# Scores from 64-row products in the two row halves of TensorE, expert weights fetched during the selection, a new order in the last head

## The chip, the cores and the metric

One core of a Trainium2 chip runs the whole kernel. The metric is the device time of the run in microseconds: 3378.23 as the median of three runs (3377.21 to 3379.72). One more execution was recorded by the profiler. It took 3377.59, and 3375.9 of it lie between its first and last instruction; all rows below are from that execution.

## What is computed

One layer of a diffusion backbone over 2048 sample tokens and 128 prompt tokens of width 1024. Cut to what the change touches:

```python
# per head (6), two branches of 64 columns; 256 cached keys and 2048 own keys
s = einsum('bqhnd,bkhnd->bnhqk', q, k) / 8          # n = 0, 1
a = softmax(s, axis=-1)
a = a[:, 0] - lam * a[:, 1]                         # differential attention
o = einsum('bhqk,bkhv->bqhv', a, v)
...
# experts: each of 16 takes its best 256 sample and 16 prompt tokens
gates, idx = top_k(softmax(h2 @ w_router).T, cap)
hid = silu(h2[idx] @ w_gate) * (h2[idx] @ w_up)
out[idx] += (hid @ w_down) * gates
```

## The kernel before

The kernel has four stages, each a block in which every engine has its own instruction list, with semaphores between them: heads (`stage_heads`), output projection with router (`stage_output`), selection of the tokens of each expert (`stage_select`), and experts (`stage_experts`).

**Numbers in two parts.** Matmuls take 32-bit values in a reduced form. Where that isn't enough, a value is split into a high part (the value cast to the reduced form) and a low part (the rest). In `parts` each of the four vectors of a token (two queries, two keys of 64 columns) lies as 64 high and 64 low columns. `turn_kq` transposes this, so that queries and keys stand with their high parts on partitions 0 to 63 and the low parts on 64 to 127. The queries go to device memory and come back twice (`load_queries`): as they are, and with the halves swapped. One matmul of 128 rows with the first form gives high by high plus low by low, one with the second form gives the two mixed products. `scores` (L683 to L726) adds both in PSUM for each bank of 512 keys.

**A step of the heads.** Heads run one after the other, each in 17 steps (`run_steps`: some written out, the others a loop of pairs). A step handles three things at once: the scores and exponentials of tile i of this head, the rest of the attention of tile i - 1, and the projection of q, k and v of tile i for the next head. For each of two branches c the 2304 keys are two groups, (0, 1024) and (1024, 2304); head 6 has three, (0, 1024), (1024, 2048), (2048, 2304). Of each group TensorE makes the scores, VectorE the maximum (`maximum`), of both groups the negated maximum (`negate`), then ScalarE the exponentials (`exps`), which free the banks. With both branches done, VectorE makes the coefficient (`coefficient`) and mixes the two in five pieces (`mix`, one of two blocks of 128 keys, four of four). TensorE transposes each piece (`turn`), ScalarE copies four of them out and VectorE one (`copy_turned`), and TensorE multiplies them with the values (`weighted`). VectorE scales the result (`evacuate`), it is normalized, transposed by `turn_out` and split by `split_out`.

TensorE's order in heads 1 to 5 is written out in `body` and `attention_back`: scores c = 0 with `turn(0)` inside, `turn(1)`, `weighted(0)`, `turn(2)`, `weighted(1)`, `turn(3)`, `weighted(2)`, `turn(4)`, `weighted(3)`, `weighted(4)`, scores c = 1, half of the projection, `turn_kq`, `turn_out`, the other half. VectorE's is the coefficient, two mixes, the first maximum, three mixes, the second maximum, then the same for c = 1 without mixes. Head 6 has no projection and its own order, `late_body` on each engine (L944, L1209, L1628): the last two `weighted` of a tile come after the next tile's first scores, and between lie the modulation's matmuls for the later stages.

**Selection and experts.** `stage_select` finds each expert's threshold in ten rounds: VectorE counts the affinities above a bound (L2139), TensorE judges (L2233), VectorE takes the next digit. Thereafter ranks give each token its place in an expert's list. GpSimd only sets constants up, ScalarE copies three transposes, SyncE does nothing.

`stage_experts` then starts: SyncE loads a row block, two gate rows and the weights in slabs of 1 MB through a ring of four (`e_raw`), ScalarE casts a slab's high part, VectorE subtracts the low one into a ring of three (`e_w`). For the first expert VectorE compares all slots with the places (`one_hot`), TensorE makes the token list of it (`make_list`), VectorE reads it, GpSimd gathers 256 rows by indirect DMA, TensorE picks the prompt rows (`pick`) and transposes the gathered rows (`turn`), ScalarE and VectorE split these, and the first matmul (L2449) can run. All other experts prepare the next list and gather while the current one is multiplied.

Of the kernel before, what the change touches and what calls it, by code (L numbers as in the profile page):

```python
# [20 lines left out]
F32 = mybir.dt.float32  # L21
# [51 lines left out]
class Slot:  # L73
# [3 lines left out]
    def __init__(self, h, i, j=None, odd=0, first=None):  # L77
# [4 lines left out]
        self.prev_par = 1 - self.par if ref or h >= 2 else 0  # L82
        self.zero = j is None and i == 0
# [90 lines left out]
def stage_heads(nc, g, io, outs, held):  # L174
# [4 lines left out]
    TGROUPS = [[0, 1]] + [list(range(b, b + 4)) for b in range(2, BLOCKS, 4)]  # L179
# [4 lines left out]
    with ExitStack() as ctx:  # L184
# [234 lines left out]
        def _(sp):  # L419
# [4 lines left out]
            def load_queries(t, prior):  # L424

                if t.front == "sample":
# [243 lines left out]

        def act_copies(s):
            return {"sample": ACT_COPIES, "prompt": 1, None: 0}[s.back]
# [9 lines left out]
        def _(pe):  # L682
            def scores(s, c):  # L683
# [13 lines left out]
                for n, (lo, hi) in enumerate(groups_of(s)):  # L697
# [14 lines left out]
                    for first, last in parts_of:  # L712
# [33 lines left out]
            def weighted(s, n):  # L746
# [197 lines left out]
            def late_body(s):  # L944
# [87 lines left out]
        def _(act):  # L1032
# [55 lines left out]
            def copy_past(s):  # L1088
# [3 lines left out]
                nc.scalar.copy(kT[:, s.h % 2, :, 0:PAST], ps_t[:, 0, :].rearrange("p (c n) -> p c n", c=2)  # L1092
# [64 lines left out]
            def copy_kq(s):  # L1157
# [3 lines left out]
                nc.scalar.copy(kT[:, 0, :, PAST + P * (s.i - 1):PAST + P * s.i],  # L1161
# [47 lines left out]
            def late_body(s):  # L1209
# [7 lines left out]
                for n in range(ACT_COPIES):  # L1217
                    copy_turned(s, n)
                exps(s, 1)
# [69 lines left out]
        def _(pool):  # L1289
# [30 lines left out]
            def low_kq(s):  # L1320
# [3 lines left out]
                nc.gpsimd.tensor_tensor(parts[:, :, 1, :].bitcast(F32R), rot[:], parts[:, :, 0, :],  # L1324
# [53 lines left out]
        def _(dve):  # L1378
# [56 lines left out]
            def copy_past(s):  # L1435
                dve.wait_ge(past_ready, s.h + 1)
                nc.vector.tensor_copy(kT[:, s.h % 2, :, 0:PAST], ps_t[:, 0, :].rearrange("p (c n) -> p c n", c=2)
                                      ).then_inc(past_copied, 1)

            def copy_kq(s):  # L1440
# [3 lines left out]
                else:  # L1444
# [4 lines left out]
                    kdst = kT[:, s.h % 2, :, bass.ds(PAST + P * (s.i - 1), P)]  # L1449
# [579 lines left out]
def stage_select(nc, g, held):  # L2029
# [4 lines left out]
    with ExitStack() as ctx:  # L2034
# [38 lines left out]
        step, ranks, iotas, vals = sem("sel_step"), sem("ranks"), sem("iotas"), sem("vals_made")  # L2073
# [8 lines left out]
        @block.gpsimd  # L2082
        def _(pool):
            nc.gpsimd.iota(lane[:], [[1, P]], base=P, channel_multiplier=-1).then_inc(made_lanes, 1)
            nc.gpsimd.iota(offset[:, 0:1], [[0, 1]], base=0, channel_multiplier=1).then_inc(made_lanes, 1)
            for n, value in enumerate((1.0, float(RATIO))):
                nc.gpsimd.memset(ones[:, n, :], value).then_inc(set_up, 1)
            pool.wait_ge(set_up, 2)
            for n in range(2):
                nc.gpsimd.affine_select(out=tri[:, n, :], in_=ones[:, n, :], compare_op=ALU.is_gt, fill=0.0, base=0,  # L2090
                                        pattern=[[1, P]], channel_multiplier=-1).then_inc(tri_made, 1)
# [673 lines left out]
```

## Time and profile before

| | |
|---|---|
| median of three runs | 3378.23 us |
| the profiled execution, and its span | 3377.59 us, 3375.9 us |
| TensorE busy | 3178.2 us (94%) |
| VectorE busy | 2266.6 us (67%) |
| ScalarE busy | 1625.8 us (48%) |
| GpSimd busy | 629.2 us (19%) |
| score matmuls (L724), busy | 469.8 us in 1920 |
| maxima (L1406), busy | 520.7 us in 428 |
| products with the values (L762), busy | 471.1 us in 3456 |
| experts' first matmul | 2113.85 us from the span's start |

A profile's busy time is the union of an engine's instructions; those of matmuls overlap, so the mean length of one is longer than the distance between two. A row of the timeline has the start, the time from the first to the last end, engine, line and form, a count where equal instructions were merged, and in brackets the idle time before it with what ended it. PEld is TensorE's loading of weights.

### The profile page before, as it was taken

How to read it: one execution, taken by the hardware profiler on the slowest of the kernel's cores; microseconds unless marked ns; L12 is line 12 of the kernel's file. 1: busy time of each engine (PE TensorE's matmuls, PEld its weight loads, DVE VectorE, ACT ScalarE, POOL GpSimd, SP SyncE). 2: the span in 40 equal slices, each digit the busy share in tenths (PEclk: the TensorE clock that was granted, in tenths of full speed). 3: DMA queues.
4: the chain of work that ended last, by engine and by line, in shares of the span. 5: the costliest groups of instructions: out<-in, count | busy, mean ns of one | idle time of the engine just before them, and what ended most of it. 6: DMA issues, size and time to landing. Idle time of an engine off the chain costs nothing. (4 is left out here: it accounts for less than half of the span.)

```text
span 3375.9 us, 69515 instructions
## 1 busy us (share of the span) xinstructions
PE 3178.2 (94%) x23550; PEld 2970.1 (88%) x23550; DVE 2266.6 (67%) x3792; ACT 1625.8 (48%) x3586; POOL 629.2 (19%) x854
## 2 busy tenths in 40 slices
PE   6989999999999999998988993999999999999998
PEld 4979989989988998997766882999999999999998
DVE  4878878878877887877874447555565555555553
ACT  4646656656656665665542111444444344444442
POOL 2532323232233223231000000000100000000001
PEclk9989999999999999999998995999999999999999
DMA  8654343344334334332316542556666666566553
GB/s 292 241 172 132 111 142 121 115 131 135 115 115 146 115 121 148 122 112 93 107 59 246 196 170 90 191 183 185 186 194 191 192 193 191 184 190 187 184 186 102
DMA packets 373846, 530.68 MB, mean 157 GB/s; under 512 B 29658, under 2 KB 321754, under 8 KB 358490
## 3 DMA queue, kind: packets, MB, share of 16 engines
q1 hardware_dynamic: 363996, 494.52, 44.8%
q0 software_dynamic: 9728, 34.61, 4.5%
q8 instruction: 67, 1.10, 0.1%
q14 instruction: 55, 0.45, 0.0%
HBM read 439.10 MB, written 89.16 MB: 156 GB/s over the span
## 5 line engine op out<-in xcount | busy, mean ns | idle before, releaser
L2449 PE MATMUL ps_gu<-xT,e_w 128*128 128x272 f32 x6144 | 788.3, 290 | 3.9 <-DVE xT L2624 3.9
L2449 PEld LDWEIGHTS ps_gu<-xT,e_w 128*128 128x128 f32 x6144 | 778.8, 189 | 4.5 <-issue 4.3
L2613 DVE TENSOR_TENSOR e_w<-e_raw,e_w 128x2048 fp32r<-128x2048 f32 x192 | 440.0, 2291 | 419.1 <-ACT e_w L2521 419.1
L1054 ACT ACTIVATE e<-ps_s,negm 128x1024 f32<-128x1024 f32 (+2 forms) x416 | 474.0, 1146 | 252.8 <-DVE negm L1414 252.8
L1406 DVE TENSOR_REDUCE mx<-ps_s 128x1 f32<-128x1024 f32 (+3 forms) x428 | 520.7, 1233 | 70.1 <-PE ps_s L724 69.6
L762 PE MATMUL ps_m<-v,aT 128*128 128x128 f32 x3456 | 471.1, 279 | 6.4 <-ACT aT L1040 3.8
L724 PE MATMUL ps_s<-kT,qT 128*128 128x512 f32 (+1 forms) x1920 | 469.8, 385 | 7.4 <-ACT e L1054 6.8
L762 PEld LDWEIGHTS ps_m<-v,aT 128*128 128x128 f32 x3456 | 420.7, 191 | 34.6 <-issue 14.5
L724 PEld LDWEIGHTS ps_s<-kT,qT 128*128 128x128 f32 x1920 | 347.7, 191 | 77.3 <-ACT e L1054 14.9
L2468 PE MATMUL ps_gu<-hid,e_w 128*128 128x272 f32 x3072 | 412.3, 291 | 0.0
L792 PE MATMUL ps_m<-w,hT 128*128 128x384 f32 x2040 | 391.3, 339 | 3.9 <-DVE o L1464 3.9
L2468 PEld LDWEIGHTS ps_gu<-hid,e_w 128*128 128x128 f32 x3072 | 392.5, 188 | 0.0
L2521 ACT CAST e_w<-e_raw 128x2048 fp32r<-128x2048 f32 x192 | 365.5, 1904 | 3.0 <-DMA e_raw<-w_up 2.5
L792 PEld LDWEIGHTS ps_m<-w,hT 128*128 128x128 f32 x2040 | 348.6, 188 | 5.4 <-issue 5.4
L1399 DVE SCALAR_TENSOR_TENSOR e<-e,coef 128x512 f32<-128x512 f32 (+1 forms) x480 | 309.9, 694 | 3.4
L1040 ACT COPY aT<-ps_t 128x512 f32<-128x512 f32 (+2 forms) x390 | 203.4, 531 | 214.9 <-PE ps_t L743 214.9
L743 PE MATMUL ps_t<-ident,e 128*128 128x128 f32 x1728 | 270.2, 276 | 17.4 <-DVE e L1399 15.6
L743 PEld LDWEIGHTS ps_t<-ident,e 128*128 128x128 f32 x1728 | 199.5, 141 | 48.6 <-DVE e L1399 35.4
L1922 PE MATMUL ps_y<-wo,cat_o 128*128 128x512 f32 x816 | 199.2, 401 | 18.8 <-DMA cat_o<-cat_d 16.6
L1922 PEld LDWEIGHTS ps_y<-wo,cat_o 128*128 128x128 f32 x816 | 153.9, 192 | 51.8 <-DMA cat_o<-cat_d 17.0
L1293 POOL TENSOR_TENSOR r<-ms,nhalf 128x4 f32<-128x4 f32 x102 | 109.6, 1074 | 473.4 <-ACT ms L1066 473.4
L2550 ACT CAST hid<-e_h 128x544 fp32r<-128x544 f32 x64 | 41.5, 648 | 316.7 <-DVE e_h L2656 316.7
(296 smaller groups left out, 3276.7 us busy)
## 6 DMA issues: line engine op xcount, KB each, us to landing
hT<-hT_d SPq DMA_DIRECT2D x85, 1024.0 KB, 5.3
e_raw<-w_gate SPq DMA_DIRECT2D x64, 1024.0 KB, 5.0
e_raw<-w_up SPq DMA_DIRECT2D x64, 1024.0 KB, 5.0
e_raw<-w_down SPq DMA_DIRECT2D x64, 1024.0 KB, 5.7
tab<-tabs_d SPq DMA_DIRECT2D x85, 256.0 KB, 2.7
hT_d<-hT SPq DMA_DIRECT2D x17, 1024.0 KB, 4.0
cat_o<-cat_d SPq DMA_DIRECT2D x17, 1024.0 KB, 6.1
w_lent<-w_ada SPq DMA_DIRECT2D x16, 1024.0 KB, 5.3
```

What stands on the lines that cost most here:

```text
L724: mm = nc.tensor.matmul(ps_s[:, at + x - lo:at + y - lo], lhs, keys, start=(half == 0), stop=(half == 1))
L743: mm = nc.tensor.transpose(ps_t[:, n % 2, m * P:m * P + P], src[:, b * P:b * P + P], g.ident[:])
L762: mm = nc.tensor.matmul(ps_m[:, 0:P], aT[:, n % 2, m * P:m * P + P], vals, start=(b == 0), stop=(b == last))
L792: mm = nc.tensor.matmul(projected(s), hT[:, s.par, a, k, :], w[:, s.h % 2, b, k, :], start=(k == 0 and a + b == 0), stop=(k == KD - 1 and ...
L1054: nc.scalar.activation(out, src, ACT.Exp, bias=negm[:, s.par, c:c + 1], scale=HD ** -0.5, accum_out=acc).then_inc(exp_done.sem, 1)
L1399: nc.vector.scalar_tensor_tensor(a, b, coef[:], a, ALU.mult, ALU.add).then_inc(mixed.sem, 1)
L1406: nc.vector.tensor_reduce(mx[:, c, n:n + 1], ps_s[:, at:at + hi - lo], AX, ALU.max).then_inc(mx_part.sem, 1)
L1922: mm = nc.tensor.matmul(ps_y[:, par, half, :], cat[:, par, k, a, :], w[:, b, k, 512 * half:512 * half + 512], start=(k == 0 and a + b == 0 ...
L2449: mm = nc.tensor.matmul(ps_gu[:, 2 * (s % 2) + f, 0:SLOTS], w_view(s, a)[:, k, f * P:f * P + P], xT[:, b, k, :], start=(k == 0 and a + b = ...
L2468: mm = nc.tensor.matmul(ps_gu[:, 2 * (d % 2) + f, 0:SLOTS], w_view(s, a)[:, k, f * P:f * P + P], hid[:, b, k, :], start=(k == 0 and a + b ...
L2521: nc.scalar.copy(w[:, s % RING, 0, :], raw[:, s % RAW, :]).then_inc(w_hi, 1)
L2613: nc.vector.tensor_tensor(w[:, s % RING, 1, :], raw[:, s % RAW, :], w[:, s % RING, 0, :].bitcast(F32), ALU.subtract).then_inc(w_lo, 1)
```

## The change

**Scores.** For a pair of banks (1024 keys) of a sample tile, four matmuls stay, but in another form: two of 128 rows make the mixed products, two of 64 rows make high by high; the product of the low parts is left out for these keys. The two 64-row matmuls use rows 0 to 63 for the first bank of the pair and rows 64 to 127 for the second. For that, keys and queries of odd tiles are stored with the low part above the high one (`odd_tile`), the keys of even tiles fill even banks and those of odd tiles odd ones (`key_columns`, `keys_of_bank`), the 256 cached keys move to the end, the values are read in the matching order (`v_block`), and the two forms of the queries are put so that the first always has high above low. The last 256 keys keep their two 128-row matmuls.

**Head 6.** `turn(2)` stands before `weighted(1)`, `turn_out` before `weighted(2)`; on ScalarE the copy of the last piece comes after the first exponential of the second branch.

**Selection and experts.** SyncE loads the first four slabs, the row block and the gate rows during the selection. ScalarE casts the first three slabs there, and GpSimd makes their low parts, in quarters of 512 columns, each pair of quarters released at the end of a round from the second on. In the experts' stage the first expert's one-hot is 16 comparisons with a scalar for each partition instead of one with a broadcast operand, and SyncE's next slabs wait until the first gather has landed.

```diff
         self.prev_par = 1 - self.par if ref or h >= 2 else 0
...
-    TGROUPS = [[0, 1]] + [list(range(b, b + 4)) for b in range(2, BLOCKS, 4)]
+    SBLOCKS = T // P
+    TGROUPS = [[SBLOCKS, SBLOCKS + 1]] + [list(range(b, b + 4)) for b in range(0, SBLOCKS, 4)]
...
-                    sp.dma_start(qT[:, t.par, 0:2 * P].bitcast(F32), turned).then_inc(qT_in[t.par].sem, 16)
+                    same = qT[:, t.par, 2 * P * t.i_mod:2 * P * t.i_mod + 2 * P]
+                    swap = qT[:, t.par, 2 * P * (1 - t.i_mod):2 * P * (1 - t.i_mod) + 2 * P]
+                    sp.dma_start(same.bitcast(F32), turned).then_inc(qT_in[t.par].sem, 16)
                     for a in range(2):
-                        sp.dma_start(qT[HD * a:HD * a + HD, t.par, 2 * P:4 * P].bitcast(F32),
+                        sp.dma_start(swap[HD * a:HD * a + HD].bitcast(F32),
                                      turned[HD - HD * a:P - HD * a]).then_inc(qT_in[t.par].sem, 16)
...
+        def odd_tile(s):
+            return 1 if not s.zero and s.i_mod == 0 else 0
+
+        def key_columns(s):
+            return T // 2 * odd_tile(s) + (s.i - 1 - odd_tile(s)) * (P // 2)
+
+        def keys_of_bank(k):
+            return T if k == 4 else T // 2 * (k % 2) + 512 * (k // 2)
+
+        def v_block(b):
+            if b >= SBLOCKS:
+                return b - SBLOCKS
+            k = b // 4
+            return NPAST + 2 * (4 * (k // 2) + b % 4) + k % 2
+
...
+                        if s.front == "sample" and last - first == 1024:
+                            banks = (first // 512, first // 512 + 1)
+                            for u, k in enumerate(banks):
+                                x = keys_of_bank(k)
+                                mm = nc.tensor.matmul(ps_s[:, 512 * k:512 * k + 512],
+                                                      stationary[:, (2 * (1 - u) + c) * P:(2 * (1 - u) + c + 1) * P],
+                                                      kT[:, head % 2, c, x:x + 512], start=True, stop=False)
+                            for u, k in enumerate(banks):
+                                x = keys_of_bank(k)
+                                rows_ = slice(HD * u, HD * u + HD)
+                                mm = nc.tensor.matmul(ps_s[:, 512 * k:512 * k + 512],
+                                                      stationary[rows_, (2 * u + c) * P:(2 * u + c + 1) * P],
+                                                      kT[rows_, head % 2, c, x:x + 512], start=False, stop=True)
+                            continue
...
-                    vals = v[:, head % 2, b, :] if s.back == "sample" else vp[:, head % 2, :]
-                    last = BLOCKS - 1 if s.back == "sample" else 0
-                    mm = nc.tensor.matmul(ps_m[:, 0:P], aT[:, n % 2, m * P:m * P + P], vals, start=(b == 0),
-                                          stop=(b == last))
+                    vals = v[:, head % 2, v_block(b), :] if s.back == "sample" else vp[:, head % 2, :]
+                    last = 4 if s.back == "sample" else 0
+                    mm = nc.tensor.matmul(ps_m[:, 0:P], aT[:, n % 2, m * P:m * P + P], vals, start=(n == m == 0),
+                                          stop=(n == last and m == len(blocks) - 1))
...
                 turn(s, 1)
                 scores(s, 1)
                 weighted(s, 0)
+                turn(s, 2)
                 weighted(s, 1)
-                turn(s, 2)
                 turn(s, 3)
-                weighted(s, 2)
                 if late(p):
                     mx_part.wait(pe, s, 2 * len(groups_of(s)))
                     turn_out(p)
+                weighted(s, 2)
                 turn(s, 4)
...
-                nc.scalar.copy(parts[:, :, 0, :].bitcast(F32R), rot[:]).then_inc(hi_done.sem, 1)
+                nc.scalar.copy(parts[:, :, odd_tile(s), :].bitcast(F32R), rot[:]).then_inc(hi_done.sem, 1)
...
-                for n in range(ACT_COPIES):
+                for n in range(ACT_COPIES - 1):
                     copy_turned(s, n)
-                exps(s, 1)
+                exps(s, 1, slice(0, 1))
+                copy_turned(s, ACT_COPIES - 1)
+                exps(s, 1, slice(1, None))
...
+RAW, RING, EARLY = 4, 3, 3
...
+        @block.sync
+        def _(sp):
+            for s in range(RAW):
+                sp.dma_start(g.raw[:, s, :].rearrange("p (k n) -> p k n", n=256), slab_source(io, 0, s)
+                             ).then_inc(g.raw_in[s], 16)
+            sp.dma_start(g.h2p[:], g.h2[NS * P:NT * P, :]).then_inc(g.h2p_in, 16)
+            sp.dma_start(g.gate2[:, 0, :], g.mod[0, 5 * D:6 * D].partition_broadcast(P)).then_inc(g.gate2_in, 16)
+            sp.dma_start(g.gate2[:, 1, :], g.mod[1, 5 * D:6 * D].partition_broadcast(P)).then_inc(g.gate2_in, 16)
...
+                if r >= 1:
+                    round_steps.append(made[0])
+            g.round_steps = round_steps
...
+            for s in range(EARLY):
+                pool.wait_ge(g.w_hi, s + 1)
+                for n in range(4):
+                    if n % 2 == 0:
+                        pool.wait_ge(step, g.round_steps[2 * s + n // 2])
+                    sl = slice(512 * n, 512 * n + 512)
+                    nc.gpsimd.tensor_tensor(g.ew[:, s, 1, sl], g.raw[:, s, sl], g.ew[:, s, 0, sl].bitcast(F32),
+                                            ALU.subtract).then_inc(low_part, 1)
+                pool.wait_ge(low_part, 4 * s + 4)
+                pool.sem_inc(g.w_lo, 1)
...
+            for s in range(EARLY):
+                act.wait_ge(g.raw_in[s], 16)
+                nc.scalar.copy(g.ew[:, s, 0, :], g.raw[:, s, :]).then_inc(g.w_hi, 1)
...
-                for s in range(SLABS):
+                for s in range(0 if before else RAW, SLABS):
+                    if not before and s == RAW:
+                        sp.wait_ge(gathered, 32)
...
+                if isinstance(e, int) and e == 0 and s < EARLY:
+                    return
...
+            def first_hot():
+
+                for t in range(NS):
+                    ins = nc.vector.tensor_scalar(hot[:, t, :], g.slots[:], place_0[:, t:t + 1], None, ALU.is_equal)
+                ins.then_inc(hot_done, 1)
+                nc.vector.tensor_tensor(hot_p[:], g.slots[:, 0:CAPP], g.place[:, NS, 0:1].broadcast_to([P, CAPP]),
+                                        ALU.is_equal).then_inc(hot_done, 1)
...
-            dve.wait_ge(found_set, 1)
-            one_hot(0)
+            nc.vector.tensor_copy(place_0[:], g.place[:, 0:NS, 0]).then_inc(found_set, 1)
+            nc.vector.tensor_copy(vcur[:], g.vals[:, :, 0, :]).then_inc(hot_done, 1)
+            dve.wait_ge(found_set, 2)
+            first_hot()
```

## Rows read from the trace of the kernel before

**Rows 1.** most of heads 2 to 5: busy time by engine, granted clock, DMA

```profile
485.00:1455.00 970.00, 948.05 (x6243) 864.28 (x6243) 771.41 (x1585) 601.94 (x1654) 291.00 (x442) 1.00 0.41 127
```

**Rows 2.** waits in the same stretch: total us, times, longest

```profile
PEld ps_t L743 <- DVE e L1399: 18.0, 54, 0.6
```

**Rows 3.** timeline of one tile of head 3: start us, us, engine, instruction, idle before

```profile
902.32 0.19 ACT L1054 ACTIVATION_READ_ACCUMULATOR e<-ps_s,negm 128x1 f32 x1
902.60 2.01 PE L724 MATMUL ps_s<-kT,qT 128*128 128x512 f32 x8
905.39 2.07 DVE L1399 SCALAR_TENSOR_TENSOR e<-e,coef 128x512 f32<-128x512 f32 x3
906.19 0.66 PE L743 MATMUL ps_t<-ident,e 128*128 128x128 f32 x4
911.29 2.31 PE L724 MATMUL ps_s<-kT,qT 128*128 128x512 f32 x10
912.50 1.23 DVE L1406 TENSOR_REDUCE mx<-ps_s 128x1 f32<-128x1024 f32 x1 [0.57 <-PE ps_s L724]
917.91 0.20 ACT L1054 ACTIVATION_READ_ACCUMULATOR e<-ps_s,negm 128x1 f32 x1
```

**Rows 4.** TensorE's groups by shape, whole span: busy us, mean ns

```profile
L724 PE MATMUL ps_s<-kT,qT 128*128 128x512 f32 x1536 | 405.9, 406 | 7.4 <-ACT e L1054 6.8
L841 PE MATMUL ps_s<-hT_lent,cosp 128*32 128x512 f32 x16 | 1.9, 598 | 0.0
```

**Rows 5.** chain that ended last, at an expert's list: start us, us, what

```profile
2146.05 0.81 PE ps_x L2396 x32
2146.85 0.10 PE ps_x L2398
```

**Rows 6.** timeline of two tiles of head 6

```profile
1575.78 2.69 DVE L1406 TENSOR_REDUCE mx<-ps_s 128x1 f32<-128x1024 f32 x3 [0.19 <-PE ps_s L724]
1582.94 2.69 DVE L1406 TENSOR_REDUCE mx<-ps_s 128x1 f32<-128x1024 f32 x3 [0.28 <-PE ps_s L724]
1585.85 0.15 DVE L1414 TENSOR_SCALAR negm<-mxc 128x1 f32<-128x1 f32 x1
1586.83 1.13 ACT L1054 ACTIVATE e<-ps_s,negm 128x1024 f32<-128x1024 f32 x1
1587.91 0.35 DVE L1480 TENSOR_SCALAR cat_h<-ps_s,sg 128x128 fp32r<-128x128 f32 x1 [1.03 <-PE ps_s L833]
1589.33 2.69 DVE L1406 TENSOR_REDUCE mx<-ps_s 128x1 f32<-128x1024 f32 x3
```

**Rows 7.** timeline of the experts' start

```profile
2090.44 4.42 DVE L2577 TENSOR_TENSOR hot<-slots,place 128x4096 bf16<-128x4096 bf16 x1
2096.18 5.02 PE L2409 MATMUL ps_d<-hot_all,h_prompt 128*128 128x256 f32 x12
2098.52 0.96 POOL L2358 DMA_INDIRECT xg<-h_d,i_next  x1 [0.30 <-issue]
2106.79 3.14 PE L2422 MATMUL ps_gu<-ident,xg 128*128 128x128 f32 x16 [4.74 <-DMA xg<-h_d,i_next]
2113.85 8.37 PE L2449 MATMUL ps_gu<-xT,e_w 128*128 128x272 f32 x51 [3.92 <-DVE xT L2624]
```

**Rows 8.** timeline of the selection's set-up and of one round

```profile
2040.01 1.59 DVE L2123 TENSOR_SCALAR offset<-offset 128x1 uint32<-128x1 uint32 x1
...
2050.88 2.35 DVE L2139 TENSOR_SCALAR_CACHE_REDUCE passing<-affT,bound 128x2048 bf16<-128x2048 f32 x1
2053.73 0.15 DVE L2144 TENSOR_SCALAR offset<-offset 128x1 uint32<-128x1 uint32 x1
2054.62 2.35 DVE L2139 TENSOR_SCALAR_CACHE_REDUCE passing<-affT,bound 128x2048 bf16<-128x2048 f32 x1
```

**Rows 9.** GpSimd's groups, whole span: busy us, mean ns

```profile
L1304 POOL TENSOR_TENSOR cosp<-qkn,tab 128x256 f32<-128x256 f32 x102 | 74.5, 730 | 452.2 <-DVE qkn L1427 452.2
```

**Rows 10.** DMA issues by line: count, KB each, median us to landing

```profile
xg<-h_d,i_next POOLq DMA_INDIRECT x32, 5.1
```

More of the change, by code:

```diff
@@ L1091, in copy_past @@
                     act.wait_ge(pool_saved[0], LATE_SAVED)
-                nc.scalar.copy(kT[:, s.h % 2, :, 0:PAST], ps_t[:, 0, :].rearrange("p (c n) -> p c n", c=2)
+                nc.scalar.copy(kT[:, s.h % 2, :, T:KEYS], ps_t[:, 0, :].rearrange("p (c n) -> p c n", c=2)
                                ).then_inc(past_copied, 1)
@@ L1160, in copy_kq @@
                 nc.scalar.copy(qT_out[:, s.par, :], ps_t[:, 1, 0:2 * P]).then_inc(kq_copied.sem, 1)
-                nc.scalar.copy(kT[:, 0, :, PAST + P * (s.i - 1):PAST + P * s.i],
+                nc.scalar.copy(kT[:, 0, :, key_columns(s):key_columns(s) + P],
                                ps_t[:, 1, 2 * P:4 * P].rearrange("p (c n) -> p c n", c=2)).then_inc(kq_copied.sem, 1)
@@ L2026, in _, with open_weights, slab_source, stage_select @@
             run_tiles(pool, body)
-def stage_select(nc, g, held):
+RAW, RING, EARLY = 4, 3, 3
+def open_weights(nc, g, ctx):
+    g.raw = ctx.enter_context(nc.sbuf_tensor("e_raw", [P, RAW, 2048], F32))
+    g.ew = ctx.enter_context(nc.sbuf_tensor("e_w", [P, RING, 2, 2048], F32R))
+    g.h2p = ctx.enter_context(nc.sbuf_tensor("h2_prompt", [P, D], F32))
+    g.gate2 = ctx.enter_context(nc.sbuf_tensor("gate2", [P, 2, D], F32))
+    g.raw_in = [ctx.enter_context(nc.semaphore(f"raw_in{q}")) for q in range(RAW)]
+    g.w_hi, g.w_lo, g.h2p_in, g.gate2_in = (
+        ctx.enter_context(nc.semaphore(n)) for n in ("e_whi", "e_wlo", "h2p_in", "gate2_in"))
+def slab_source(io, e, s):
+    name, q = ("w_down", s - 8) if s >= 8 else ("w_gate" if s % 2 == 0 else "w_up", s // 2)
+    src = io[name][0].rearrange("e (k p) n -> e p k n", p=P)
+    return src[bass.ds(e, 1), :, :, 256 * q:256 * q + 256].rearrange("o p k n -> (o p) k n")
+def stage_select(nc, g, io, held):
     ROUNDS, STEPS = 10, 8
@@ L2191, in _ @@
             g.sel_steps = (wide_done, masks_done, sel_done)
+        @block.gpsimd
+        def _(pool):
+            nc.gpsimd.iota(lane[:], [[1, P]], base=P, channel_multiplier=-1).then_inc(made_lanes, 1)
+            nc.gpsimd.iota(offset[:, 0:1], [[0, 1]], base=0, channel_multiplier=1).then_inc(made_lanes, 1)
+            for n, value in enumerate((1.0, float(RATIO))):
+                nc.gpsimd.memset(ones[:, n, :], value).then_inc(set_up, 1)
+            pool.wait_ge(set_up, 2)
+            for n in range(2):
+                nc.gpsimd.affine_select(out=tri[:, n, :], in_=ones[:, n, :], compare_op=ALU.is_gt, fill=0.0, base=0,
+                                        pattern=[[1, P]], channel_multiplier=-1).then_inc(tri_made, 1)
+            nc.gpsimd.iota(g.slots[:], [[1, CAP]], base=1, channel_multiplier=0,
+                           allow_small_or_imprecise_dtypes=True).then_inc(iotas, 1)
+            nc.gpsimd.iota(g.vals[:, :, :, 0], [[0, NT], [0, NE]], base=0, channel_multiplier=1,
+                           allow_small_or_imprecise_dtypes=True).then_inc(iotas, 1)
+            nc.gpsimd.iota(g.vals[:, :, :, 1], [[1, NT], [0, NE]], base=0, channel_multiplier=0,
+                           allow_small_or_imprecise_dtypes=True).then_inc(iotas, 1)
+            nc.gpsimd.memset(g.tile_off[:], 0.0).then_inc(iotas, 1)
+            pool.wait_ge(iotas, 4)
+            nc.gpsimd.memset(g.tile_off[:, 0:1], float(T)).then_inc(iotas, 1)
+            clear_spent(pool, spent)
+            for s in range(EARLY):
[8 more added lines that the diff above has]
+                pool.sem_inc(g.w_lo, 1)
         @block.scalar
@@ L2286, in stage_experts @@
         ps_x = ctx.enter_context(nc.psum_tensor("ps_x", [P, 512], F32))
-        raw_in = [sem(f"raw_in{q}") for q in range(RAW)]
-        w_hi, w_lo, slab_done = sem("e_whi"), sem("e_wlo"), sem("slab_done")
-        gate2_in = sem("gate2_in")
+        raw_in, w_hi, w_lo, h2p_in, gate2_in = g.raw_in, g.w_hi, g.w_lo, g.h2p_in, g.gate2_in
+        sems.extend(raw_in + [w_hi, w_lo, h2p_in, gate2_in])
+        slab_done = sem("slab_done")
         moved, hot_done, listed, found_done, idx_done, gs1, gs2 = (
@@ L2518, in split @@
                 wait_positive(act, raw_in[s % RAW], 16 * (3 * e + s // RAW + 1))
-                if not (isinstance(e, int) and e == 0 and s < RING):
-                    wait_read(act, e, s - RING)
+                wait_read(act, e, s - RING)
                 nc.scalar.copy(w[:, s % RING, 0, :], raw[:, s % RAW, :]).then_inc(w_hi, 1)
@@ L2563, in _ @@
                 picked(p)
-            for s in range(2):
-                split(0, s, True)
             place_prompt(0)
@@ L2607, in split @@
             def split(e, s, more):
+                if isinstance(e, int) and e == 0 and s < EARLY:
+                    return
                 if s >= SLABS:
@@ L2673, in _ @@
                 picked(p)
-            for s in range(2):
-                split(0, s, True)
             for p in range(PAIRS):
```

52 lines of the change are left out of this document (13 added, 39 removed).

## The prediction

> **What bounds the kernel now.** I read the page's engine shares first, then the busy times of a long stretch, the waits, one tile of the timeline, and last the three places the change touches. TensorE is at 98% of its time over most of heads 2 to 5 and at full granted clock [rows 1], which alone would say: every matmul taken away is time. The waits say otherwise. In the same stretch (970 us, some 62 tiles of 15.6 us) the transposes of `turn` wait 54 times on VectorE's `mix`, 18.0 us [rows 2], while VectorE in its turn waits 0.57 us for the scores [rows 3]. A TensorE that waits once in nearly every tile isn't the bound by itself: a ring through three engines is.
>
> One tile of head 3 shows the ring [rows 3]. ScalarE's last exponential of the tile before ends at 902.51. VectorE then makes the coefficient, two mixes, the first maximum and, by 906.08, its third mix (3.57 us). TensorE's `turn(2)` starts 0.11 later and TensorE works without a gap to its second scores at 911.29 (5.10). VectorE's maximum starts 1.21 after that, and the two maxima, the negation and the exponentials take 5.61, to 918.11. The sum is 15.60 us, the period, so nothing outside this ring is late by more than its slack. On TensorE the ring runs only from `turn(2)` to the first group of the second scores. The scores `c = 0`, the rest of the scores `c = 1`, both projection halves and the transposes of q and k lie beside it.
>
> Behind the heads, the selection stage is VectorE rounds with TensorE nearly idle, and the experts' first matmul comes at 2113.85, after a one-hot from 2090.44, a gather issued by 2099.48, and transposes that waited 4.74 us for the gather [rows 7]. The 16 experts after that are TensorE without gaps and are untouched.
>
> **The change part by part: 64-row products.** A 512-column score matmul takes 0.23 us: eight in 2.01 us, the last 0.41 of its own [rows 3, 4], so (2.01 - 0.406)/7. Each set of 1024 keys had four; now two full ones and two of 64 rows in different row halves. If the two run together the set costs three, and a tile (two branches, two sets each) loses four: 0.92 us of TensorE, over 80 tiles of heads 1 to 5 and 16 of head 6 about 88 us. That they can run together no row shows directly. The nearest: the modulation's matmuls on 32-column strips, sixteen of 598 ns in 1.9 us [rows 4], that is five at a time. I take it for row halves as well.
>
> What lies on the path is one set of the four, the first of `c = 1`. The two sets of `c = 0` only make TensorE arrive 0.46 us earlier at `turn(2)`, where it already waits for the mix; the second set of `c = 1` is finished while VectorE reduces the first. So the ring loses 0.23 us, less what it costs to go from 128 to 64 rows within that set. No row shows this; the nearest is the prompt's list, a matmul of 16 columns between full ones: it takes 0.10 us from start to start, against 0.81/32 = 0.025 for its neighbours [rows 5], so 0.075 for two changes, 0.04 for one. From below the price is 0 (then the ring gains 0.23). From above, a weight load no longer hidden under the matmul before costs about what stands between a matmul's 0.41 own duration and its 0.23 spacing, 0.18 [rows 3, 4], which leaves the ring 0.05. I take 0.06, near the row: 0.17 us a tile, on the 15 tiles of each of heads 1 to 5 that run the whole ring (75): 12.5 us, with ends 4 and 17. The other switches, seven a tile, fall into TensorE's slack: 0.33 it waits now and 0.69 that it gains beside the ring, enough up to 0.14 a switch.
>
> The Trainium skill (TensorEngine Tiling (Array Packing), Key Properties) says that changing the tiling mode, not merely the tile, drains TensorE. It gives no gain here but names the mechanism of the first rival; by my 0.04 the trace makes the drain small for column strips, and no row shows it for rows.
>
> Storing odd keys low above high, the new column order of the keys and the past's place at the end change addresses only: as many casts, copies, transposes and loads as before, and `mix(0)`, `turn(0)` still take two blocks. I cost them at nothing; a slower address calculation would sit on VectorE's queue, which waits on TensorE later in each tile anyway [rows 3].
>
> **Head 6 in its new order.** Its tile takes 13.55 us (maximum to maximum, 1575.78 to 1589.33) [rows 6]. The negation of `c = 1` ends at 1586.00, but the exponentials start at 1586.83, since ScalarE is at the copies of `turn(2)` and `turn(3)`. The transpose of the output stands behind `weighted(2)`, and VectorE waits 1.03 us for it, until 1587.91. Afterwards the copy of `turn(2)` lies before the negation and the first exponential comes at once, so the next scores no longer wait for ScalarE but for TensorE's own order: from the negation 0.35 to `turn_out`, 0.1, eight products 0.9, four transposes 0.45, then scores (0.69 with 0.06 for the switch) and 0.35 to the maximum, 2.9 to 2.95 against 3.33 now. That is 0.38; the 0.28 us that the maximum of `c = 1` waits for scores [rows 6] shrinks by 0.17. So 0.55 x 15 = 8.2 us. From below 0 (TensorE waits for the norm instead of hiding it), from above VectorE's two waits gone, 1.3 x 15 = 19.
>
> **Selection.** ScalarE's three casts and the DMAs lie under rounds in which both are idle. GpSimd gets twelve subtractions of 512 columns; one of 256 takes 0.73 [rows 9], so 1.46 each, a pair 2.9 in a round of 3.74 [rows 8], released at the round's start. VectorE's scalar operation on `offset` stretched to 1.59 us under GpSimd's setup work, against 0.15 in a quiet round [rows 8]: the same operation comes 2.85 us after the round's start, as the pair ends. At most six rounds by 0.3, and a first pair out of step 1 more: between 0 and 2.8 us lost, I take 0.5.
>
> **The experts' start.** Before: 2113.85. (1) The one-hot of 4.42 becomes 16 scalar comparisons; the price of one lies between 0.15, the quiet scalar operation [rows 8], and 4.42/16 = 0.28, plus the start of each: 2.4 to 5.4, I take 2.4; the list is ready 2 us earlier. (2) The gather no longer shares the DMA engines with four megabytes of weights. Its second issue ends about 2097.4; it landed 7.3 us after that before (to 2106.79), takes 5.1 from issue beside the experts' loads [rows 10], and can't land before its own issue ends, 0.96. I take 3.5 from issue, 2100. (3) TensorE has the sixteen picks first, 5.02 for twelve [rows 7] and 1.0 for the rest, from 2094.6: also 2100.6. (4) Transposes 3.14 [rows 7], then the last copy and subtraction 1.3 and a start of 0.25: first matmul at 2105.3. That is 8.5 us, between 4.0 (slow comparisons and a gather of 5.1) and 9.7. All three slabs are then split, and the fourth is needed only three slabs later.
>
> In a sentence apart: by the Trainium skill (VectorE: DVE Perf Modes, The perf-mode tier table) a bf16 scalar operation on SBUF runs at four times the rate and a two-tensor one at twice; an estimate from its 693 ns for 2048 elements makes the comparisons about 2 us. The trace disagrees on the second half, 4.42 us for 4096 elements is the plain rate.
>
> **Sum.** 12.5 + 8.2 + 8.5 - 0.5 = 28.7 us off the profiled execution's own 3377.59 (span 3375.9), 3348.9. That execution lies 0.6 below the median of the runs, 3378.23, so the median comes out at 3349.5.
>
> **Rivals.** *First, the halves don't overlap, or switching is dear (slower).* Place: TensorE's stream in the score sets. If the two 64-row matmuls run one after the other, a set costs four as before plus two switches, eight a tile. With 0.33 us of slack it turns into a loss in the heads from 0.04 a switch, and for the whole kernel from about 0.07, where 75 x (0.56 - 0.33) outweighs the 14 us of the other parts (head 6 without its 0.17, 5.7, and 8.0). At 0.12: 75 x 0.63 = 47, 3377.6 + 47 - 14 = 3411; at 0.18 3447. For it: no row shows row halves. Against: the column strips and the cheap 16-column matmul [rows 4, 5].
>
> *Second, TensorE is the bound after all.* If VectorE's chain moves up with TensorE, all four matmuls count: 75 x (0.92 - 8 x 0.04) = 45 to 69, with the other parts 3377.6 - 61 or - 85, 3293 to 3317, say 3305. For it 98% [rows 1]; against it the waits [rows 2] and the ring that closes to the hundredth.
>
> *Third, the switch eats the ring's 0.23*, at 0.18 to 0.25 with overlap: nothing from heads 1 to 5, the rest as forecast: 3377.6 - 14 = 3364.
>
> **How the numbers follow.** Forecast 0.54 (its own range 3338 to 3359), first rival 0.14, second 0.12, third 0.20. A measurement of this kernel can tell 0.2%, 6.8 us, from no change. Below 3371.5 lie the forecast, the second and nearly all of the third: 0.84. Within 0.2%: the third's tail and the cheap end of the first, 0.05. Slower: 0.11. The range runs from 3312, inside the second rival, to 3385, inside the first; about one in ten is left out on either side.
>
> **What would show it.** Right: the 64-row matmuls of a pair start within some 0.1 us of each other; the tile of head 3 has 15.4 us, and the wait of `turn` on the mix grows to about 0.8 a tile; head 6 has 13.0; the experts' first matmul comes 8 us earlier after the last place; rounds stay 3.74. Wrong: pairs 0.2 us apart and a tile of 15.7 or more (first rival); a tile of 14.9 and no waits on the mix (second); a tile still at 15.6 with waits of 0.6 or more (third); rounds over 4 us or a gather that still lands 7 us after its issue would break the last two parts.

## The result, and the profile after

The changed kernel is slower: 3396.5 us as the median of five runs (3394.7 to 3398.7), beside 3378.6 for the kernel before in five runs on the same chip; the ratio is 1.0052, its 95% interval 1.0039 to 1.0066. The forecast was 3349.5, with a range up to 3385. Of its terms, the experts' start came out near (9.2 us for 8.5), and the selection lost nothing where 0.5 was taken. Head 6 gave 2.9 of its 8.2 us. The 64-row products, meant to bring 12.5 us in heads 1 to 5, lost time instead: over the whole kernel they cost 32 to 35 us (e1 and e2 below).

In the changed kernel's file `scores` has its full products at L742, the 64-row products at L748 and the last 256 keys at L757; `turn` is L776, `mix` L1434, `maximum` L1441. First the busy times of the stretch of [rows 1] (columns: stretch; its length; busy time and count of TensorE, weight loads, VectorE, ScalarE, GpSimd; granted clock; DMA share; GB/s):

```profile
485.00:1455.00 970.00, 953.67 (x6084) 784.38 (x6083) 754.71 (x1544) 584.27 (x1610) 284.88 (x434) 0.99 0.40 124
```

and the waits in it (total us, times, longest):

```profile
PEld ps_s L748 <- issue: 84.7, 232, 0.5
PEld ps_s L742 <- issue: 26.1, 108, 0.2
DVE mx L1441 <- PE ps_s L757: 14.4, 58, 0.5
PEld ps_t L776 <- DVE e L1434: 3.6, 8, 0.6
```

TensorE is busy 5.6 us longer than in [rows 1], and VectorE works 17 us less in the same 970: fewer tiles pass. The wait that showed the ring, `turn` on the mix with 18.0 us in 54 waits [rows 2], has shrunk to 3.6 in 8. TensorE no longer arrives early; it has become the bound. A new wait stands on the other side: the second maximum waits for the scores of the last 256 keys, 58 times. And weight loads that follow a change between 128 and 64 rows sit idle before they start, most of all those of the 64-row products.

The timeline of the second branch's scores in a tile of head 3, which answers to the last two starts of [rows 3], shows one such change after the other:

```profile
914.29 0.71 PE L742 MATMUL ps_s<-kT,qT 128*128 128x512 f32 x2
914.93 0.19 PEld L748 LDWEIGHTS ps_s<-kT,qT 64*128 64x128 f32 x2 [0.36 <-issue]
914.93 0.51 PE L748 MATMUL ps_s<-kT,qT 64*128 64x512 f32 x2
915.37 0.73 PE L742 MATMUL ps_s<-kT,qT 128*128 128x512 f32 x2
915.48 1.23 DVE L1441 TENSOR_REDUCE mx<-ps_s 128x1 f32<-128x1024 f32 x1 [0.56 <-PE ps_s L748]
916.03 0.50 PE L748 MATMUL ps_s<-kT,qT 64*128 64x512 f32 x2
917.00 1.49 DVE L1441 TENSOR_REDUCE mx<-ps_s 128x1 f32<-128x1280 f32 x1 [0.23 <-PE ps_s L757]
```

Two full products start 0.23 apart, so the pair could start 0.46 after the first of them; it starts 0.66 after (915.37 to 916.03), 0.20 late. The two of a pair do run together: both lie in 0.50 us, about the length of one, and the page's group says the same for all 768:

```profile
L748 PE MATMUL ps_s<-kT,qT 64*128 64x512 f32 x768 | 192.8, 499 | 0.0
```

192.8 us of busy time over 384 pairs is 0.50 a pair, with a mean of 0.499 for one matmul. From the pair to the next full product it takes 0.44 (914.93 to 915.37) where 0.23 would do: 0.21 late again. A set of 1024 keys takes 1.08 us (914.29 to 915.37). With four full products it took 4 x 0.23 = 0.92. The overlap gains 0.23, the two changes lose 0.4.

Head 6 in its new order, answering to [rows 6]:

```profile
1594.63 2.74 DVE L1441 TENSOR_REDUCE mx<-ps_s 128x1 f32<-128x1024 f32 x3 [0.21 <-PE ps_s L748]
1601.94 2.69 DVE L1441 TENSOR_REDUCE mx<-ps_s 128x1 f32<-128x1024 f32 x3 [0.27 <-PE ps_s L748]
1604.85 0.15 DVE L1449 TENSOR_SCALAR negm<-mxc 128x1 f32<-128x1 f32 x1
1605.04 1.11 ACT L1087 ACTIVATE e<-ps_s,negm 128x1024 f32<-128x1024 f32 x1
1605.80 0.34 DVE L1515 TENSOR_SCALAR cat_h<-ps_s,sg 128x128 fp32r<-128x128 f32 x1
1607.99 2.69 DVE L1441 TENSOR_REDUCE mx<-ps_s 128x1 f32<-128x1024 f32 x3 [0.19 <-PE ps_s L748]
```

The exponentials now follow the negation at once, and the split of the output no longer waits 1.03 us. The tile has 13.36 us (1594.63 to 1607.99) against 13.55, not the 13.0 forecast.

The experts' start, answering to [rows 7], with a pair of GpSimd's subtractions in a selection round, answering to [rows 8, 9]:

```profile
2084.89 2.35 DVE L2184 TENSOR_SCALAR_CACHE_REDUCE passing<-affT,bound 128x2048 bf16<-128x2048 f32 x1
2084.94 2.49 POOL L2267 TENSOR_TENSOR e_w<-e_raw,e_w 128x512 fp32r<-128x512 f32 x2 [1.17 <-DVE cand L2196]
2087.75 0.15 DVE L2189 TENSOR_SCALAR offset<-offset 128x1 uint32<-128x1 uint32 x1
2088.63 2.34 DVE L2184 TENSOR_SCALAR_CACHE_REDUCE passing<-affT,bound 128x2048 bf16<-128x2048 f32 x1
...
2119.87 0.17 DVE L2236 SCALAR_TENSOR_TENSOR place<-ps_rp,sel 128x16 bf16<-128x16 f32 x1
2120.81 3.22 DVE L2660 TENSOR_SCALAR hot<-slots,place 128x256 bf16<-128x256 bf16 x16
2125.22 4.49 PE L2483 MATMUL ps_d<-hot_all,h_prompt 128*128 128x256 f32 x12
2127.56 0.96 POOL L2432 DMA_INDIRECT xg<-h_d,i_next  x1 [0.30 <-issue]
2133.15 1.97 PE L2496 MATMUL ps_gu<-ident,xg 128*128 128x128 f32 x16 [2.58 <-DMA xg<-h_d,i_next]
2137.21 5.02 PE L2523 MATMUL ps_gu<-xT,e_w 128*128 128x272 f32 x38 [2.09 <-DVE xT L2707]
```

A round still takes 3.74 us (2084.89 to 2088.63), and the scalar operation on `offset` still 0.15: GpSimd's pair is done by then. From the end of the last place (2120.04) to the first expert matmul it is 17.2 us; it was 24.1 (from 2089.77).

### The profile page after: what moved, and what is told of

It is laid out like the page before. It is cut to its first block and busy times, and to the rows that moved or that the text cites. A ratio compares the mean times of both kernels' runs of the same rounds, so it can differ in the third digit from the quotient of the medians.

```text
span 3397.0 us, 69563 instructions
## 1 busy us (share of the span) xinstructions
PE 3218.3 (95%) x23550; PEld 2870.6 (85%) x23550; DVE 2265.8 (67%) x3805; ACT 1627.5 (48%) x3586; POOL 643.1 (19%) x866
## 5 line engine op out<-in xcount | busy, mean ns | idle before, releaser
L2696 DVE TENSOR_TENSOR e_w<-e_raw,e_w 128x2048 fp32r<-128x2048 f32 x189 | 433.1, 2292 | 416.0 <-ACT e_w L2596 416.0
L1441 DVE TENSOR_REDUCE mx<-ps_s 128x1 f32<-128x1024 f32 (+3 forms) x428 | 522.8, 1234 | 87.3 <-PE ps_s L748 64.2
L1434 DVE SCALAR_TENSOR_TENSOR e<-e,coef 128x512 f32<-128x512 f32 (+1 forms) x480 | 309.6, 692 | 3.4
L776 PE MATMUL ps_t<-ident,e 128*128 128x128 f32 x1728 | 276.1, 278 | 9.5 <-DVE e L1434 8.1
L742 PE MATMUL ps_s<-kT,qT 128*128 128x512 f32 x768 | 274.1, 438 | 5.9 <-ACT e L1087 5.5
L776 PEld LDWEIGHTS ps_t<-ident,e 128*128 128x128 f32 x1728 | 197.4, 142 | 37.6 <-issue 19.5
L748 PE MATMUL ps_s<-kT,qT 64*128 64x512 f32 x768 | 192.8, 499 | 0.0
```

The costliest lines, as they stand in the source:

```text
L742: mm = nc.tensor.matmul(ps_s[:, 512 * k:512 * k + 512], stationary[:, (2 * (1 - u) + c) * P:(2 * (1 - u) + c + 1) * P], kT[:, head % 2, c, ...
L776: mm = nc.tensor.transpose(ps_t[:, n % 2, m * P:m * P + P], src[:, b * P:b * P + P], g.ident[:])
L1434: nc.vector.scalar_tensor_tensor(a, b, coef[:], a, ALU.mult, ALU.add).then_inc(mixed.sem, 1)
L1441: nc.vector.tensor_reduce(mx[:, c, n:n + 1], ps_s[:, at:at + hi - lo], AX, ALU.max).then_inc(mx_part.sem, 1)
L2696: nc.vector.tensor_tensor(w[:, s % RING, 1, :], raw[:, s % RAW, :], w[:, s % RING, 0, :].bitcast(F32), ALU.subtract).then_inc(w_lo, 1)
```

## The experiments

Theory T1: the pairs overlap, but each change between 128-row and 64-row matmuls costs TensorE about 0.2 us; with eight of them a tile TensorE becomes the bound. The rivals put the loss on the key layout, the order of head 6, the number of 64-row matmuls, or a missing overlap. All ratios below are against the kernel before, timed beside each run on the same chip: 3378.6 for the changed kernel, 3381.0 for e1 to e4, 3380.1 for e5 to e7. The tile of head 3 and of head 6 is the distance from one coefficient to the next in the timeline; tiles alternate between two lengths.

| kernel | median, us | ratio, 95% interval | head 3, us | head 6, us |
|---|---|---|---|---|
| before | | | 15.60, 15.80 | 13.56, 13.44 |
| changed | 3396.5 | 1.0039 to 1.0066 | 15.90, 16.22 | 13.36, 13.26 |
| e1_full_rows | 3364.2 | 0.9943 to 0.9971 | 15.60, 15.80 | 13.22, 13.12 |
| e2_scores_only | 3415.6 | 1.0092 to 1.0123 | 15.90, 16.22 | 14.03, 13.93 |
| e3_fewer_switches | 3359.8 | 0.9925 to 0.9953 | 15.57, 15.78 | 13.16, 13.07 |
| e4_same_half | 3485.2 | 1.0289 to 1.0321 | 16.75, 17.15 | 14.29, 14.20 |
| e5_more_switches | 3653.4 | 1.0784 to 1.0817 | 18.32, 18.74 | 15.88, 15.80 |
| e6_cross_only | 3318.7 | 0.9801 to 0.9831 | 15.13, 15.34 | 12.58, 12.40 |
| e7_prefetch_only | 3370.8 | 0.9958 to 0.9983 | 15.60, 15.80 | 13.56, 13.44 |

**e1_full_rows.** The pair on all rows, everything else kept:

```diff
-                                rows_ = slice(HD * u, HD * u + HD)
+                                rows_ = slice(0, P)
```

> The changed kernel with both matmuls of a pair on all 128 rows (four full products a set again, as before the change); key layout, head-6 order and the experts' prefetch stay. Theory T1 (each change between 128-row and 64-row matmuls costs TensorE about 0.2 us, eight a tile, so TensorE became the bound): the head-3 tile goes back to 15.6 us, the median to the kernel before less 9.2 (experts' start, as read from the trace after) less 5.7 (head 6 without its share of the shorter sets): 3363 to 3365. Rival R-b (the loss sits in the new key columns, the moved past block or the head-6 order): stays within 8 us of the changed kernel, 3388 or more.

Measured 3364.2. The waits of TensorE on the mix in the same stretch are back as well:

```profile
PEld ps_t L776 <- DVE e L1434: 17.0, 50, 0.6
DVE mx L1441 <- PE ps_s L757: 1.1, 4, 0.3
```

The tiles are those of the kernel before to the hundredth, with the new key columns and the past moved to the end: the layout costs nothing, the whole loss sits in the 64-row pairs, and R-b falls.

**e2_scores_only.** The reverse: the kernel before with the first part of the change alone. The diff against the changed kernel puts back `late_body` on TensorE and ScalarE and the whole of `stage_select` and `stage_experts` of before.

> The kernel before with the 64-row scores and the key layout they need, and nothing else (old order of head 6, no prefetch). T1: the changed kernel's time plus what the other two parts gained, 9.2 and 5.7: 3408 to 3413, the head-3 tile at 16.1. R-b (the head-6 order or the prefetch did the damage): below 3390.

Measured 3415.6, 34.7 above the kernel before (the forecast interval missed by 2.6). e1 gained 16.8, the changed kernel lost 17.9: 34.7 - 16.8 = 17.9, so the parts add up, as closely as medians can show it that were taken beside 3378.6 and beside 3381.0.

**e3_fewer_switches.** The same matmuls in another order: in the second set of a branch the pair comes first, next to the pair of the first set.

```diff
-                            for u, k in enumerate(banks):
-                                ...
-                                                      kT[:, head % 2, c, x:x + 512], start=True, stop=False)
-                            for u, k in enumerate(banks):
-                                ...
-                                                      kT[rows_, head % 2, c, x:x + 512], start=False, stop=True)
+                            flip = first == 1024
+                            for part in ((1, 0) if flip else (0, 1)):
+                                if part == 0:
+                                    for u, k in enumerate(banks):
+                                        ...
+                                                              kT[:, head % 2, c, x:x + 512], start=not flip, stop=flip)
+                                else:
+                                    for u, k in enumerate(banks):
+                                        ...
+                                                              kT[rows_, head % 2, c, x:x + 512], start=flip, stop=not flip)
```

> The changed kernel, but the second set of each branch starts with its 64-row pair and ends with its two full products, so that the pairs of both sets stand side by side: two changes of mode a branch in place of four, the same matmuls. T1 (price on the change of mode): TensorE has 0.8 us less a tile, the tile falls to the old ring, 15.6, head 6 by another 0.2 to 0.4: 3352 to 3362. Rival R-c (price on each 64-row matmul, 0.1 us, however they are ordered): within 5 us of the changed kernel.

Measured 3359.8. The timeline of the same two sets shows four 64-row products without a change between them:

```profile
911.84 0.30 PEld L752 LDWEIGHTS ps_s<-kT,qT 64*128 64x128 f32 x4 [0.36 <-issue]
911.84 0.73 PE L752 MATMUL ps_s<-kT,qT 64*128 64x512 f32 x4
912.50 0.30 PEld L745 LDWEIGHTS ps_s<-kT,qT 128*128 128x128 f32 x2 [0.37 <-issue]
912.50 0.74 PE L745 MATMUL ps_s<-kT,qT 128*128 128x512 f32 x2
```

Two pairs and one change take 0.66 (911.84 to 912.50): 0.23 a pair and 0.20 for the change. The price is on the change, not on a 64-row matmul, and R-c falls. With four changes a tile TensorE has its slack again and the ring sets the time (`turn` waits on the mix 58 times in the stretch of [rows 1], 22.2 us); it is shorter by 0.02 to 0.03, which is 0.23 gained less 0.20 for the one change that lies on the ring. This version is faster than both kernels: 0.6%, or 21.1 us, under the one before. But 16.8 of these are there without the pairs (e1); the pairs themselves, in this order, add 4.3.

**e4_same_half.** Both matmuls of a pair on the same row half. The second one then multiplies low parts by low parts, so the high-by-high product of the odd banks is left out:

```diff
-                                rows_ = slice(HD * u, HD * u + HD)
+                                rows_ = slice(0, HD)
```

> The changed kernel with both matmuls of a pair on rows 0 to 63 (the second one's product is of other parts, so the scores of odd banks are not the reference's). T1 with overlap by row halves: the pair runs one after the other, 0.23 to 0.4 us more a set, four sets a tile, and TensorE is the bound: 0.9 to 1.6 us a tile over 75 tiles and more in head 6, 3470 to 3540. Rival R-a (the halves do not run together; a 64-row matmul is merely as quick as it shows): no change, 3394 to 3399.

Measured 3485.2, 88.7 above the changed kernel.

```profile
932.97 0.73 PE L748 MATMUL ps_s<-kT,qT 64*128 64x512 f32 x2
933.63 0.74 PE L742 MATMUL ps_s<-kT,qT 128*128 128x512 f32 x2
934.29 0.73 PE L748 MATMUL ps_s<-kT,qT 64*128 64x512 f32 x2
934.95 0.50 PE L757 MATMUL ps_s<-kT,qT 128*128 128x256 f32 x2
```

The pair now takes 0.73 where it took 0.50, and 0.66 to the next product instead of 0.43: the second matmul runs after the first, 0.23 later. Separate row halves are what makes them overlap; R-a falls. The tile grows by 0.85 to 0.93, about four times 0.23, as it must where TensorE is the bound.

**e5_more_switches.** Each full product followed by its 64-row product, four changes a set:

```diff
                             for u, k in enumerate(banks):
                                 x = keys_of_bank(k)
                                 ...
                                                       kT[:, head % 2, c, x:x + 512], start=True, stop=False)
-                            for u, k in enumerate(banks):
-                                x = keys_of_bank(k)
                                 rows_ = slice(HD * u, HD * u + HD)
                                 ...
                                                       kT[rows_, head % 2, c, x:x + 512], start=False, stop=True)
```

> The changed kernel with the same sixteen score matmuls, but each bank's full product followed at once by its 64-row product: four changes of mode a set in place of two, and no two 64-row matmuls side by side. T1 (0.2 us a change): a set takes 4 x 0.23 + 4 x 0.2 = 1.7 us against 1.08, four sets a tile, so 2.5 us a tile over 75 tiles of heads 1 to 5 and 15 of head 6: 3396.5 + 225 = about 3620; head-3 tile at 18.5. Rival R-d (the price is paid once for a set, whatever changes in it; only the overlap is lost, 0.23 a set as in the run with both products on one row half): 3480.

Measured 3653.4; the tile has 18.32 and 18.74, as T1 said, and R-d falls.

```profile
930.13 0.49 PE L746 MATMUL ps_s<-kT,qT 64*128 64x512 f32 x1
930.55 0.50 PE L743 MATMUL ps_s<-kT,qT 128*128 128x512 f32 x1
930.98 0.50 PE L746 MATMUL ps_s<-kT,qT 64*128 64x512 f32 x1
931.41 0.50 PE L743 MATMUL ps_s<-kT,qT 128*128 128x512 f32 x1
```

Every product starts 0.42 to 0.43 after the one before, 0.20 more than the 0.23 without a change, in either direction. About 20 of the 33 us over the expected 3620 lie in some ten tiles that take 1 to 2.5 us more than their like; the last section shows what the clock does in such a place. The rest was not traced.

**e6_cross_only.** The pair left out, and with it the high-by-high part of the scores of 2048 keys:

```diff
-                                                      kT[:, head % 2, c, x:x + 512], start=True, stop=False)
-                            for u, k in enumerate(banks):
-                                ...
-                                                      kT[rows_, head % 2, c, x:x + 512], start=False, stop=True)
+                                                      kT[:, head % 2, c, x:x + 512], start=True, stop=True)
```

> The changed kernel without the 64-row products: each set of 1024 keys has its two full products alone, so the high-by-high part of the scores is left out. Theory T2 (once nothing is paid for the mode, the ring through VectorE and ScalarE is the bound, and only the first set of the second branch counts): against the kernel with four full products, 0.46 us a tile over 75 tiles, and as much in head 6: 3364 - 41 = 3323, tiles of 15.15 and 15.35, TensorE waiting for the mix. Rival R-e (TensorE is the bound by itself, all four sets count): 1.84 us a tile, 3364 - 165 = 3199, tiles of 13.9.

Measured 3318.7, tiles of 15.13 and 15.34, within 0.02 of the ring less 0.46; R-e falls. TensorE lost four times 0.46 us a tile and only one of the four shows. So it is right that, with nothing paid for the mode, the ring is the bound and only the first set of the second branch counts.

**e7_prefetch_only.** e1 with the old order of head 6 on TensorE and ScalarE, which leaves the key layout and the experts' prefetch:

```diff
-                turn(s, 2)
                 weighted(s, 1)
+                turn(s, 2)
                 turn(s, 3)
+                weighted(s, 2)
                 if late(p):
                     mx_part.wait(pe, s, 2 * len(groups_of(s)))
                     turn_out(p)
-                weighted(s, 2)
                 turn(s, 4)
...
-                for n in range(ACT_COPIES - 1):
+                for n in range(ACT_COPIES):
                     copy_turned(s, n)
-                exps(s, 1, slice(0, 1))
-                copy_turned(s, ACT_COPIES - 1)
-                exps(s, 1, slice(1, None))
+                exps(s, 1)
```

> The changed kernel with full products in place of the pairs and the old order of head 6: what is left of the change is the key layout and the prefetch of the experts' weights. By the trace after, the prefetch is worth 9.2 us and the layout nothing: 3378.6 to 3381 (the kernel before) less 9.2, 3369 to 3372, head-6 tiles at 13.5 as before. Rival: the head-6 order was worth nothing and the prefetch all of the 16.8 us by which the kernel with full products and both parts beat the one before: 3364.

Measured 3370.8, 9.3 below the kernel before. The order of head 6 is then worth 3370.8 - 3364.2 = 6.6 by the medians with full products. Its timeline shows 0.33 a tile, 5 us over 15 tiles; the runs of either kernel spread over 3 to 5 us, so the trace is the better figure.

## Why the prediction was wrong

**The step that failed** is the price of a change between 128 and 64 rows: taken as 0.06 us, bounded by 0 and 0.18, measured at 0.20 to 0.21 in each direction. It rested on the prompt's list [rows 5], where a matmul of 16 columns stands between full ones. That row was read too low, as its timeline in the kernel before shows:

```profile
2145.89 0.96 PE L2396 MATMUL ps_x<-vcur,hot 128*128 128x5 bf16 x32
2146.78 0.17 PE L2398 MATMUL ps_x<-vcur,hot_p 128*16 128x5 bf16 x1
2146.88 1.28 PE L2449 MATMUL ps_gu<-xT,e_w 128*128 128x272 f32 x8
```

The last of the 32, 0.17 long, starts at 2146.68, so there is 0.10 in front of the 16-column matmul as well as behind it: 0.07 for each change, not 0.04. Even so read, the row would have forecast a gain: a change in the columns of the weights, among matmuls that stream 5 columns, was no measure for a change of rows among matmuls that stream 512. The upper end, 0.18 for a weight load no longer hidden, was the better guess: in the trace of after that load does wait, 0.36 us idle, and starts with its matmul. The value was placed near the cheap row although the ends lay far apart and both rows were distant.

**What follows from it was in the prediction's own working.** The slack was said to be enough up to 0.14 a change. With 0.20 TensorE needs 8 x 0.20 - 0.92 = 0.68 us more a tile, less 0.33 of slack: 0.35 over the ring. Measured: 16.06 less 15.70 as means of the two tile lengths, 0.36. Over 75 tiles that is 27 us lost, in place of 12.5 won; the stretch before the selection grew by 30.3 (its first instruction at 2068.19 against 2037.90), made of these 27, about 2.4 up to the first whole tile of head 1, 3.6 in three tiles with a lower clock, and -2.9 in head 6.

**The rivals.** The first, "the halves don't overlap, or switching is dear", decided the sign by its second half alone; its times, 3411 and 3447, were too high because they took away the overlap as well. The third had overlap and a price of 0.18 to 0.25, which is what happened, and said "nothing from heads 1 to 5". That broke its own limit: past 0.14 the other seven changes no longer fit into the slack. The case between the two, overlap and a dear change, had no time of its own; by the prediction's own slack and the 14 us of the other parts it loses past 0.18 a change: 75 x (8 x 0.18 - 0.92 - 0.33) = 14. The second rival fell with e6.

**Overlap** held: pairs lie side by side (e4 shows what happens where they don't), and the price of a 64-row pair is 0.23 as taken. It had been carried over from column strips [rows 4] to row halves, which no row showed.

**Head 6** was put at 0.55 a tile and gave 0.19. The order itself gave 0.33 in the run with full products. The 0.38 forecast for it already held the shorter set (0.75 with the switch, in place of 0.92); without that it comes to 0.21 to 0.26, so the order gave somewhat more than it had been given. The pairs were to save 0.17 in the scores of each branch and cost time instead: with the new order the tile is 0.14 longer with them than without (13.36 against 13.22), and with the old order (e2) 0.48 longer than before. What went missing is again the price.

**Selection** cost nothing, within the bounds of 0 to 2.8; 0.5 had been taken. A subtraction takes 1.25 us, not 1.46, and the pair is over before the scalar operation comes.

**The experts' start** was put at 8.5 and gave 9.2 by the trace (6.9 until the first matmul, 1.7 in the first 240 matmuls and 0.6 in the rest of the experts) and 9.3 by e7. That the sum came so near is in part luck, as terms within it were off and cancelled: the one-hot took 3.22 where 2.4 was taken; the second gather landed 5.6 after its issue began, not 3.5, so taking the weights' loads away gained less than it was given; the transposes took 1.97 in place of 3.14 and the twelve picks 4.49 for 5.02.

The Trainium skill says (TensorEngine Tiling (Array Packing), Key Properties) that a change of tiling mode drains TensorE, and this case's runs fit that: 0.20 us of delay at each change, none between two pairs in one mode (e3). The Trainium skill also says (TensorE: Matmul & The Clock Gate, The mechanism) that a weight load overlaps with matmuls in flight only where its row group differs. The trace differs on one side: full loads, 0.19 us each, are hidden under full matmuls of the same rows, which stand 0.23 apart. On the other side it agrees: the load of 64 rows behind full matmuls, whose rows it shares, isn't hidden (0.36 us idle). What the 0.20 is made of, the load that isn't hidden or the array running empty, no run here tells apart.

## What to carry to other kernels

A smaller tile on TensorE has to pay for the changes of mode around it: count them first, 0.20 us each here, and put products of one mode side by side before counting what the overlap gives. Here one pair between two changes lost 0.16 us of TensorE (1.08 for 0.92); two pairs side by side gain twice 0.23 for the same 0.40. Slack beside a ring is a budget, and each change has to be taken from it at the dear end of its bounds. Where a price has no row and the bounds straddle the point at which the sign turns, that point belongs in the forecast.

## What the runs showed of the hardware

At the start of three heads TensorE's granted clock fell in the changed kernel, where it had stayed full in the kernel before. Busy times of the first steps of head 4 in the changed kernel, in stretches of two us:

```profile
1040.00:1042.00 2.00, 0.86 (x6) 0.44 (x5) 1.67 (x3) 0.00 (x0) 1.15 (x2) 1.00 0.60 158
1042.00:1044.00 2.00, 1.59 (x7) 1.60 (x8) 1.62 (x6) 1.83 (x3) 0.00 (x0) 0.78 0.80 273
1044.00:1046.00 2.00, 2.00 (x8) 2.00 (x8) 1.18 (x5) 0.68 (x2) 0.00 (x0) 0.50 0.00 0
1046.00:1048.00 2.00, 2.00 (x9) 0.89 (x7) 1.20 (x2) 1.70 (x11) 0.01 (x1) 0.87 0.47 106
```

and the same place in the kernel before:

```profile
1018.00:1020.00 2.00, 0.97 (x6) 0.64 (x4) 1.72 (x3) 0.26 (x1) 1.19 (x2) 1.00 0.31 75
1020.00:1022.00 2.00, 1.48 (x9) 1.27 (x10) 1.93 (x7) 1.08 (x2) 0.06 (x1) 1.00 0.92 317
```

In both TensorE stands idle for about half of the first two microseconds shown, at the change of head. Before, the clock stays at 1.00; after, it goes to 0.50, the lower of its two levels (1.2 GHz), for some three microseconds, with TensorE busy all through the row at 0.50, and that tile takes 17.14 us where its like takes 15.8. Three heads have such a tile. In e5 it lasts longer, as in the first steps of head 3:

```profile
860.00:862.00 2.00, 2.00 (x7) 2.00 (x8) 1.07 (x4) 2.00 (x4) 0.00 (x0) 0.50 0.15 47
862.00:864.00 2.00, 2.00 (x8) 1.98 (x7) 1.69 (x5) 0.13 (x2) 0.00 (x0) 0.50 0.00 0
```

Why it falls there and not in the kernel before was not tried.

GpSimd's subtractions were quicker than the smaller ones had led me to expect: two of 512 columns in 2.49 us, 1.25 each, where one of 256 took 0.73 [rows 9], while VectorE's count beside them kept its 2.35.
